# Down projection by seven-product pairs: another order of the last unit's forms, an accumulator read ahead of the partial sums, and the low part one step up

## The edit

- The order strings name each form (a: B11, b: T1, c: B21, d: B22, e: T3, g: T2, h: T4). First units keep their order, but for that of `down_b0`; in the last unit of a down pair T3 and T4 change places, so that T4, the last form that writes the first accumulator, comes before the last T3.
- `add_pair` is gone. `add_acc` adds an accumulator to x and frees it, without a wait for the partial sums, several steps ahead of them; `add_sums` adds the partial sums afterwards.
- The low part of the transposed product (`turned_low`) moves from step 4 to step 3 in `down_a0` and `down_b0`.
- In the second unit of each down pair T1 and T4 are summed on VectorE (`sum_t1`, `sum_t4`); before, all of them were made by accumulating transfers that GpSimd issues. The sums T3 and T2, the sums of inputs and the copies of the first product move by some steps, and two transposes in `down_b1` by one half.

The number of halves, of forms and of matmuls stays as it is.

```diff
--- before.py
+++ after.py
@@ -71,15 +71,15 @@
 
 
 B11, B12, B21, B22, T1, T3, T2, T4 = range(8)
-UNIT_FORMS = (B11, T1, B21, B22, T3, T2, T4)
+FORM_OF = {"a": B11, "b": T1, "c": B21, "d": B22, "e": T3, "g": T2, "h": T4}
 PART_A, PART_B = 6, 5
 
 
-FFN_ORDER = "f0f0f0f0f0ff0111111"
+FFN_ORDER = "a0b0c0d0e0gh0111111"
 PAIRS = {**{f"ffn{i}": FFN_ORDER for i in range(1, PART_A)},
-         "down_a0": "0000f0f0f0f0f1f1f1f1ff1ff1ff11", "down_a1": "f0f0f0f0f0f0f0f0f1f1f1f1f1f111",
+         "down_a0": "0000a0b0c0d0eg1ha1b1cd1hg1e111", "down_a1": "a0b0c0d0e0g0h0a0b1c1d1h1g1e111",
          **{f"ffn{i}": FFN_ORDER for i in range(PART_A, PART_A + PART_B)},
-         "down_b0": "0000f0f0ff1f1f1ff1fff1fff1"}
+         "down_b0": "0000a0c0bd1h1egac1bd1h1ge1"}
 PAIR_NAMES = list(PAIRS)
 
 
@@ -124,10 +124,14 @@
     RAW[_h], FORM[RAW_FROM + _r] = RAW_FROM + _r, _h
 N_UNITS = len(PLACE)
 
-U_BASE, _u = {}, 0
-for _name in PAIR_NAMES:
-    U_BASE[_name] = _u
-    _u += 4 if _name.startswith("ffn") else 6
+T_HERE_UNITS = [units[1] for units in PAIR_UNITS.values() if len(units) > 1]
+T_HERE = [sum(x < k for x in T_HERE_UNITS) for k in range(N_UNITS + 1)]
+T1_DMA = [k - T_HERE[k] for k in range(N_UNITS + 1)]
+
+U_BASE = {name: 4 * j for j, name in enumerate(PAIR_NAMES)}
+
+X_DONE = {name: MB * (1 + (name != "down_a0" and PAIR_NAMES.index(name) > PART_A - 1)) for name in PAIR_NAMES}
+X_DONE["down_a1"] = MB + 2
 
 
 
@@ -414,9 +419,11 @@
             if b < T1:
                 act.wait_ge(unit_in[b], 16 * (k + 1))
             elif b == T1:
-                act.wait_ge(t1_added, 16 * (k + 1))
+                act.wait_ge(t1_added, 16 * T1_DMA[k + 1])
+                act.wait_ge(t_here, 2 * T_HERE[k] + (k in T_HERE_UNITS))
             elif b == T4:
-                act.wait_ge(t4_added, 16 * (k + 1))
+                act.wait_ge(t4_added, 16 * T1_DMA[k + 1])
+                act.wait_ge(t_here, 2 * T_HERE[k + 1])
             else:
                 act.wait_ge(t_made, 2 * k + (1 if b == T3 else 2))
             act.wait_ge(half_used, h - RING + 1)
@@ -744,6 +751,8 @@
 
             residual(0)
             for k in range(N_UNITS):
+                if k in T_HERE_UNITS:
+                    continue
                 pool.wait_ge(unit_in[B11], 16 * (k + 1))
                 pool.wait_ge(t_made, 2 * k + 1)
                 pool.dma_start(unit[T1][:], unit[B11][:], accum_op=ALU.add).then_inc(t1_added, 16)
@@ -1150,7 +1159,7 @@
                             pe.wait_ge(ps_free, free_from)
                             j = PAIR_NAMES.index(name)
                             if j:
-                                pe.wait_ge(u_made, U_BASE[PAIR_NAMES[j - 1]] + 4)
+                                pe.wait_ge(u_made, U_BASE[name])
                         form(name, h)
                     if n in after:
                         after[n]()
@@ -1174,7 +1183,7 @@
                 pair(f"ffn{i}", {13: turn_late(f"ffn{i}", i - 1)} if i > PART_A else {}, f_turned(max(i - 1, PART_A)))
             pe.wait_ge(ff_lo, FB // 2 - 1)
             pair("down_b0", {2: lambda: turn_f(FB // 2 - 1), 3: operand_ready(ff_lo, FB // 2)}, f_turned(FB // 2))
-            gemm("down_b1", 0, 0, 2 * PART_B, 0, 0, fx, rows=True, after={1: lambda: turn_x(1, 0), 4: lambda: turn_x(1, 1)})
+            gemm("down_b1", 0, 0, 2 * PART_B, 0, 0, fx, rows=True, after={2: lambda: turn_x(1, 0), 5: lambda: turn_x(1, 1)})
             gemm("down_b1", 0, 2 * PART_B, 2 * PART_B, 1, 0, fx, rows=True, after={1: lambda: turn_x(1, 2)})
 
             pe.wait_ge(p_lo, 1)
@@ -1627,9 +1636,7 @@
                 def stage():
                     act.wait_ge(half_used, PLACE[PAIR_UNITS[name][-1]][B11] + 1)
                     act.wait_ge(ff_prod, products)
-                    j = PAIR_NAMES.index(name)
-                    if j:
-                        act.wait_ge(u_made, U_BASE[name])
+                    act.wait_ge(res["x"], X_DONE[name])
                     f(gate_sum[:, 0], ps[0][:, 0], ACT.Copy).then_inc(p1_copied, 1)
                 return stage
 
@@ -2210,12 +2217,29 @@
                     v.tensor_tensor(unit[T3][:], unit[B12][:], unit[B22][:], ALU.add).then_inc(t_made, 1)
                 return stage
 
+            def sum_t1(k):
+
+                def stage():
+                    dve.wait_ge(unit_in[B11], 16 * (k + 1))
+                    dve.wait_ge(t_made, 2 * k + 1)
+                    v.tensor_tensor(unit[T1][:], unit[B12][:], unit[B11][:], ALU.add).then_inc(t_here, 1)
+                return stage
+
+            def sum_t4(k):
+
+                def stage():
+                    dve.wait_ge(lo_done, PLACE[k][B21] + 1)
+                    dve.wait_ge(t_made, 2 * k + 2)
+                    v.tensor_tensor(unit[T4][:], unit[B21][:], unit[T2][:], ALU.add).then_inc(t_here, 1)
+                return stage
+
             def sum_t2(k):
 
                 def stage():
-                    dve.wait_ge(t1_added, 16 * (k + 1))
+                    dve.wait_ge(t1_added, 16 * T1_DMA[k + 1])
+                    dve.wait_ge(t_here, 2 * T_HERE[k] + (k in T_HERE_UNITS))
                     if k:
-                        dve.wait_ge(t4_added, 16 * k)
+                        dve.wait_ge(t4_added, 16 * T1_DMA[k])
                         dve.wait_ge(lo_done, PLACE[k - 1][T2] + 1)
                     v.tensor_tensor(unit[T2][:], unit[T1][:], unit[B22][:], ALU.add).then_inc(t_made, 1)
                 return stage
@@ -2268,7 +2292,7 @@
                     j = PAIR_NAMES.index(name)
                     dve.wait_ge(half_used, max(PLACE[PAIR_UNITS[name][-1]][b] for b in (T2, T3)) + 1)
                     dve.wait_ge(p1_copied, j + 1)
-                    dve.wait_ge(u_made, U_BASE[name])
+                    dve.wait_ge(res["x"], X_DONE[name])
                     dve.wait_ge(ff_turned, turned)
                     v.tensor_tensor(up[:, 0], ps[0][:, 1], gate_sum[:, 0], ALU.add).then_inc(u_made, 1)
                     dve.wait_ge(u_made, U_BASE[name] + 1)
@@ -2296,19 +2320,23 @@
             def turned_low(i):
                 return lambda: f_low(i)
 
+            def add_acc(name, half, b):
+
+                def stage():
+                    count = 2 * [x for x in PAIR_NAMES if x.startswith("down")].index(name) + half + 1
+                    dve.wait_ge(half_used, pair_end(name, half) + 1)
+                    x = xtok[:, :, WIDE * b:WIDE * (b + 1)]
+                    v.tensor_tensor(x, acc[half][:], x, ALU.add).then_inc(acc_added, 1)
+                    dve.wait_ge(acc_added, count)
+                    dve.sem_inc(acc_read[half], 1)
+                return stage
+
             def add_sums(name, half, sums, b):
 
                 def stage():
-                    dve.wait_ge(u_made, U_BASE[name] + 4 + half)
+                    dve.wait_ge(u_made, U_BASE[name] + (2, 4)[half])
                     x = xtok[:, :, WIDE * b:WIDE * (b + 1)]
-                    v.tensor_tensor(x, x, sums, ALU.add).then_inc(u_made, 1)
-                return stage
-
-            def add_pair(name, half, b, count):
-
-                def stage():
-                    dve.wait_ge(u_made, U_BASE[name] + 5 + half)
-                    add_block(name, pair_end(name, half) + 1 - H0[name], half, b, count)
+                    v.tensor_tensor(x, x, sums, ALU.add).then_inc(res["x"], 1)
                 return stage
 
             def pair(name, stages):
@@ -2336,33 +2364,34 @@
             ffn(4, finish_f(3), True)
             ffn(5, finish_f(4), True)
             k = PAIR_UNITS["down_a0"][0]
-            pair("down_a0", {0: (up_add(5),), 1: (product(5),), 4: (turned_low(5),), 7: (sum_inputs(fx, 4, 2),), 9: (sums_low(2, 0),),
-                             11: (sum_t3(k + 1),), 17: (sum_t2(k + 1),), 25: (sum_t3(k + 2),),
-                             27: (lower_sums("down_a0", down_up, PART_A),), 28: (upper_sums("down_a0", down_up),),
-                             29: (add_sums("down_a0", 0, gate_sum, 0), add_pair("down_a0", 0, 0, MB + 1), sum_t2(k + 2))})
-            pair("down_a1", {0: (add_sums("down_a0", 1, down_up, 1),), 1: (add_pair("down_a0", 1, 1, MB + 2),),
-                             7: (sum_t3(k + 3),), 13: (sum_t2(k + 3),), 21: (sum_t3(k + 4),),
-                             25: (lower_sums("down_a1", down_up, PART_A), sum_inputs(ax, 0, 3)), 26: (upper_sums("down_a1", down_up),),
-                             27: (add_sums("down_a1", 0, gate_sum, 2), sums_low(3, 0)),
-                             28: (add_pair("down_a1", 0, 2, MB + 3), sum_t2(k + 4)), 29: (add_sums("down_a1", 1, down_up, 3),)})
-            ffn(6, ((add_pair("down_a1", 1, 3, 2 * MB),), ()), False)
+            pair("down_a0", {0: (up_add(5),), 1: (product(5),), 3: (turned_low(5),), 7: (sum_inputs(fx, 4, 2),), 9: (sums_low(2, 0),),
+                             11: (sum_t3(k + 1), sum_t1(k + 1)), 14: (sum_t2(k + 1),), 18: (sum_t4(k + 1),),
```

(42 more changed lines are left out.)

## What the kernel has to compute

```python
h = rms_norm(x, norm_ffn[i])
f_gate, f_up = jnp.split(h @ w_gate_up[i], 2, axis=-1)
x = x + (jax.nn.silu(f_gate) * f_up) @ w_down[i]
ple_gate = jax.nn.sigmoid(rms_norm(x, ple_norm[i]) @ w_ple_gate[i])
x = x + ple_gate * (p[i] @ w_ple_proj[i])
```

## Where the time went without the edit

| | before |
|---|---|
| time, median of 3 runs | 1776.47 us (1775.42 to 1777.78) |
| time of the profiled execution | 1779.04 us |
| its span | 1777.4 us |
| TensorE matmuls busy | 1747.2 us, 98% |
| VectorE busy | 1268.2 us, 71% |
| ScalarE busy | 922.7 us, 52% |
| GpSimd busy | 256.7 us, 14% |
| DMA read from HBM | 328.46 MB |

### Its profile

How to read it: one execution, slowest core, us unless ns; L and a number is a source line. 1 busy time by engine, 2 the same in 40 slices (tenths; PEclk the granted TensorE clock), 3 DMA queues, 4 the chain that set the end, 5 groups by cost and what they waited for, 6 DMA issues and landing times.

```text
span 1777.4 us, 24725 instructions
## 1 busy us (share of the span) xinstructions
PE 1747.2 (98%) x8888; PEld 1470.5 (83%) x8888; DVE 1268.2 (71%) x1496; ACT 922.7 (52%) x1019; POOL 256.7 (14%) x379
## 2 busy tenths in 40 slices
PE   9999999999999999999999999999999999998998
PEld 7888888889888888888888888887778888877887
DVE  7698887988867545455566778776777787767666
ACT  7764464555555444444445555545455555544455
POOL 5035070431610000000010000000000000001011
PEclk9999999999999999999999999999999999999999
DMA  8566465474657666666667776776777777755663
GB/s 272 173 187 189 145 204 167 141 218 135 193 167 227 190 194 191 192 189 189 189 196 219 217 225 211 236 212 197 207 223 229 231 215 225 211 163 166 191 210 133
DMA packets 108614, 349.59 MB, mean 197 GB/s; under 512 B 23712, under 2 KB 24112, under 8 KB 108272
## 3 DMA queue, kind: packets, MB, share of 16 engines
q1 hardware_dynamic: 88448, 320.12, 57.1%
q0 software_dynamic: 5696, 22.81, 6.7%
q10 hardware_dynamic: 14384, 5.52, 1.3%
HBM read 328.46 MB, written 3.16 MB: 187 GB/s over the span
## 4 chain that ended last, share of the span: by engine, by line
PE 83%; issue 5%; POOL 4%; DVE 3%; DMA 2%; ACT 2%; ACTq 0%; POOLq 0%; DVEq 0%; SPq 0%
PE acc L475 40%; PE acc L481 20%; PE acc L454 7%; PE acc L459 3%; PE ps L1111 3%; PE acc L1111 2%; POOL blk_t L676 2%; POOL blk_x L678 2%; PE ps L1114 1%; DVE wlo L447 1%; DMA unit<-unit 1%; PE acc L1114 1%; ACT whi L433 1%; PE ps L1085 1%; DMA diagT<-inv_out 0%
## 5 line engine op out<-in xcount | busy, mean ns | idle before, releaser
L447 DVE TENSOR_TENSOR wlo<-raw,whi 128x1024 fp32r<-128x1024 f32 x540 | 682.9, 1271 | 399.0 <-ACT whi L433 386.7
L433 ACT ACTIVATE whi<-raw 128x1024 fp32r<-128x1024 f32 x539 | 568.3, 1058 | 601.5 <-PE acc L481 468.2
L475 PE MATMUL acc<-whi,ax 128*128 128x512 f32 x2176 | 540.7, 390 | 1.6 <-DVEq L2144 1.4
L475 PEld LDWEIGHTS acc<-whi,ax 128*128 128x128 f32 x2176 | 406.2, 188 | 86.7 <-issue 1.8
L481 PE MATMUL acc<-wlo,ax 128*128 128x512 f32 x1088 | 291.1, 389 | 0.0
L481 PEld LDWEIGHTS acc<-wlo,ax 128*128 128x128 f32 x1088 | 204.2, 188 | 42.9 <-DVE wlo L447 0.3
L454 PE MATMUL acc<-ax,whi 128*128 128x512 f32 x896 | 228.6, 397 | 0.1
L454 PEld LDWEIGHTS acc<-ax,whi 128*128 128x128 f32 x896 | 160.9, 189 | 30.4 <-ACTq L1445 0.3
L447 DVE TENSOR_TENSOR wlo<-unit,whi 128x1024 fp32r<-128x1024 f32 x112 | 136.9, 1224 | 63.2 <-ACT whi L423 57.0
L423 ACT ACTIVATE whi<-unit 128x1024 fp32r<-128x1024 f32 x112 | 118.7, 1061 | 103.0 <-PE acc L481 56.5
L475 PE MATMUL acc<-whi,fx 128*128 128x512 f32 x512 | 133.0, 404 | 8.6 <-DVEq L2144 8.6
(11 more groups left out here) (331 smaller groups left out, 1784.4 us busy)
## 6 DMA issues: line engine op xcount, KB each, us to landing
raw<-in_win SPq DMA_DIRECT2D x223, 512.0 KB, 4.2
raw<-in_wgu SPq DMA_DIRECT2D x136, 512.0 KB, 4.4
raw<-in_wd SPq DMA_DIRECT2D x64, 512.0 KB, 4.4
unit<-in_wgu SPq DMA_DIRECT2D x40, 512.0 KB, 4.6
raw<-in_wb SPq DMA_DIRECT2D x32, 512.0 KB, 4.1
raw<-in_wo SPq DMA_DIRECT2D x32, 512.0 KB, 4.0
unit<-unit POOLq DMA_DIRECT2D x32, 512.0 KB, 6.2
raw<-in_wpg SPq DMA_DIRECT2D x32, 512.0 KB, 4.2
```

Source lines behind the costliest of these rows:

```text
L433: nc.scalar.activation(whi[:, s], raw[:, src], ACT.Copy).then_inc(hi_done, 1)
L447: nc.vector.tensor_tensor(wlo[:, s], src, whi[:, s].bitcast(F32), ALU.subtract).then_inc(lo_done, 1)
L475: nc.tensor.matmul(into[buf][:, m], x[:, WIDE_K * h + kt, q, m * P:(m + 1) * P], whi_w[:, s, kt], start=(m in first if isinstance(first, t ...
```

## A guess before measuring

The prediction took TensorE to bound the kernel, with only its stops able to move. From 1776.5 us it took 26.6 us for the stops and added 0.5 us: about 1750.4 us, range 1746.5 to 1757.

## On the chip

The edit saved 1.4% of the run time.

| | before | after |
|---|---|---|
| time, median | 1777.12 us (4 runs) | 1751.83 us (4 runs, 1749.87 to 1752.77) |
| span of the profiled execution | 1777.4 us | 1751.1 us |
| TensorE matmuls busy | 1747.2 us, 98% | 1738.0 us, 99% |
| VectorE busy | 1268.2 us, 71% | 1272.8 us, 73% |
| ScalarE busy | 922.7 us, 52% | 922.5 us, 53% |

The ratio is 0.9857, with a 95% interval from 0.984 to 0.9874: the change makes the kernel 25.3 us faster.

A forecast was written before the change was run, and what follows sets the result against it.

The forecast's parts named there:

- the stops are the whole loss: In the down projection, five TensorE stops cost 27.0 us, 18.1 standing and 8.9 slow matmuls; the number of matmuls stays.
- slow matmuls go with the stops: After each of the five stops TensorE's matmuls run slower for a few microseconds, 8.9 us together.
- The low part of the transposed product one step up: Two TensorE stops: the low part would follow an earlier VectorE split; 5.4 and 6.5 us go, 0.2 us stays of each.
- The accumulator's read ahead of the partial sums: Three TensorE stops for the first accumulator, which VectorE adds to x only after partial sums: 5.6, 1.7, 7.4 us go.
- T4's earlier place makes room for the read: The last T4 comes early enough that the first accumulator's add runs three or more halves before the next pair.
- The six sums on VectorE as a cost of at most a late split: Six added VectorE sums of 1.22 us replace six transfers; VectorE has about 1.5 us free for each pair of halves.
- 0.5 us for a late split or a tight hand-over before the sixth feed-forward pair: 0.5 us added for VectorE lateness; before that pair, upper sums follow a low-part split with some 0.4 us to spare.

## Afterwards

### Why the prediction was right, and where it was off

The main cause: TensorE stood five times at the ends and beginnings of the down projection's pairs for reads of PSUM that VectorE had late in its list, and each long stop was followed by matmuls at half clock. With those reads put earlier in the kernel before, and with neither the new order of the forms nor the sums on VectorE, it took 1753.98 us, against 1777.14 us before and 1751.83 us with the whole change: 23.2 of 25.3 us.

- **That the stops are the whole loss and that their number of matmuls stays** was right. The prediction summed five stops to 27.0 us, 18.1 us of standing and 8.9 us of slow matmuls. The stretch of the down projection became 25.7 us shorter, TensorE's busy time in it fell by 8.9 us with the same matmuls, and 1.3 us of losses are left.
- **That slow matmuls go with the stops** was right for the four long stops, and a third of the gain hangs on it; the prediction told it of every stop. The granted clock was 0.50 for the first eight matmuls behind a stop of 4.99 us and 1.00 behind one of 1.54 us. With the accumulator's read put back, stops of 2.15 and 1.75 us brought 0.14 and 0.13 us of slower matmuls, one of 5.14 us brought 2.35 us.
- **The low part of the transposed product one step up, 5.4 and 6.5 us to go, 0.2 us left of each**: this was right. With it alone put back the changed kernel took 1762.97 us, 11.1 us more than with the change, for an expected 11.9 us. The second of the two stops came out at 5.6 us and not at the 6.7 us of before, since its slow matmuls were 1.7 us and not 2.8 us in that execution. Left by the change were 0.35 and 0.33 us, a little above the two times 0.2 us.
- **The accumulator's read ahead of the partial sums, for which stops of 5.6, 1.7 and 7.4 us were to go whole**: they did go whole. Putting the read back behind the sums, in the new kernel, cost 11.7 us (1763.52 us) and not 14.7 us. The step that was told wrongly is what made the first of them long. The prediction laid it to the partial sums. In the trace before, these were done at 1259.7 us; then VectorE's list stood 2.1 us at the split of T1, for ScalarE, which had itself been idle 4.54 us for the transfer that makes T1, and only then came the two adds. VectorE's timeline before, and ScalarE's:

```profile
1261.81 1.22 DVE L447 TENSOR_TENSOR wlo<-unit,whi 128x1024 fp32r<-128x1024 f32 x1 [2.08 <-ACT whi L423]
1264.20 1.22 DVE L2142 TENSOR_TENSOR xT<-acc,xT 128x1024 f32<-128x1024 f32 x1
...
1260.71 1.06 ACT L423 ACTIVATE whi<-unit 128x1024 fp32r<-128x1024 f32 x1 [4.54 <-DMA unit<-unit]
```

  In the changed kernel with the late read that transfer is issued 9.3 us ahead of the next pair's first form and not 6.6 us, ScalarE is idle for 2.81 us, and the first stop costs 2.3 us in place of 5.6 us. That the earlier issue is what shortens it is read from these two traces; it wasn't run by itself.
- **That T4's earlier place makes room for the read** was right in kind, and small: with T4 last again the kernel took 1754.15 us, 2.3 us more. With T4 last and the read right behind it, the accumulator comes free in time in two of the three pairs (1.2 us are lost in the third), but in the second pair the partial sums behind the read then come late, for 0.9 us.
- **The six sums on VectorE as a cost of at most a late split**: their cost was right, their use was missed. With T1 and T4 made by transfers again the changed kernel took 1763.18 us, 11.4 us more, as T4 and T2 come up sooner in the new arrangement than a transfer can bring T4, or the T1 that T2 is summed from: ScalarE stood 7.68 us for one T4, VectorE 5.17 us for one T1. In the old arrangement, with all transfers kept, the moved reads brought 23.2 us. So the sums don't carry the gain: the new order and the early T2 need them. Together these three bring the rest, some 2 us between the medians and 1.5 us in the stretch of the down projection (451.54 against 453.00 us); how it divides among them was not run.
- **0.5 us for a late split or a tight hand-over before the sixth feed-forward pair**: the hand-over held. The late split came, in the second pair: 0.59 us. VectorE's timeline after:

```profile
1275.02 1.23 DVE L2217 TENSOR_TENSOR unit<-unit,unit 128x1024 f32<-128x1024 f32 x1 [4.38 <-DMA unit<-in_wd]
1276.16 1.22 DVE L454 TENSOR_TENSOR wlo<-raw,whi 128x1024 fp32r<-128x1024 f32 x1
...
1284.11 0.69 DVE L2189 TENSOR_TENSOR xhalf<-ax 128x512 f32<-128x512 f32 x1
...
1287.22 1.22 DVE L454 TENSOR_TENSOR wlo<-unit,whi 128x1024 fp32r<-128x1024 f32 x1
```

VectorE loses 4.38 us there to weight blocks that land late, catches up split by split with three T sums and the moved sums of inputs among them, and is late for one form, by 0.3 us in the waits view and 0.59 us by start times. That the blocks land late because their load waits for T2, which now is made two steps into the pair, fits the code but was not run by itself.

The Trainium skill, "TensorE: Matmul & The Clock Gate", section "Architectural detail: the array is 16× 32×32, not 1× 128×128", says "ACT/DVE are strict FIFO". This trace agrees: in the kernel before, VectorE idled 2.1 us, up to 1261.81 us, at the split of T1, while the add of the partial sums stood behind it in its list with the last of them complete at 1259.73 us.

In sum, the forecast took 26.6 us out and put 0.5 us in; 25.3 us came out. The difference of 0.8 us is of the size of the spread of the runs.

### What to carry to other kernels

Where a tile in PSUM is read by an engine with a long in-order list, ask of every read that frees something how early its operands are complete, and put it directly there, ahead of work that waits for others; the rest of the arithmetic can follow. Price a stop of TensorE by the starts of its matmuls until the pace is kept again: of 27 us here a third was slow matmuls, which the busy share counts as work. And when one part of a change turns out to be worth 11 us if it is taken out, run it also on the kernel before: it may only serve another part of the same change.

### What the runs showed of the hardware

- The price of a stop isn't in proportion to its length. Behind 1.54, 1.75 and 2.15 us without a matmul the clock stayed at 1.00 and the loss was 0.13 to 0.14 us. Behind stops of 2.95 to 5.14 us the matmuls were slower by 1.7 to 3.0 us, together, with granted clocks of 0.50 to 0.69 in the stretches right behind them.
- The clock can fall after the stop is over: in the first stop before, of 3.83 us, it was 1.00 in the 3.70 us in which TensorE stood and 0.64 in the 4.80 us of matmuls behind them. In the longest, of 4.99 us, it fell while TensorE stood.
- Two stops of nearly the same length cost differently: 3.87 us brought 1.7 us of slow matmuls in one execution, 3.86 us at the same place brought 2.8 us in another.
- An accumulating transfer of 512 KB within SBUF takes a median of 6.2 us from issue to landing before and 6.7 us after; a sum of the same size on VectorE takes 1.22 us. Six of them moved to VectorE cost TensorE at most 0.6 us.
